# The first 16 projection tiles computed contraction tile by contraction tile, side by side in all PSUM banks

**Profile.** The page is one execution under the profiler, slowest core; times in us unless marked ns, Lnnn a source line. Parts: engine busy times, 40 slices in busy tenths (PEclk is TensorE's granted clock), DMA queues, the critical chain, the costliest instruction groups (busy, mean ns, idle before and its releaser), DMA issues.

```text
span 1635.8 us, 29379 instructions
## 1 busy us (share of the span) xinstructions
PE 1577.1 (96%) x11682; PEld 1363.6 (83%) x11682; DVE 1135.1 (69%) x1815; ACT 726.7 (44%) x1077; POOL 286.3 (18%) x332
## 2 busy tenths in 40 slices
PE   4999988999999999999999999999999999999998
PEld 3998778786888988888996888888888898698887
DVE  5896456475787867887667568885878766755554
ACT  4444433403434354444556444435444445644443
POOL 0441445032400000001025000000000002400000
PEclk9999999999999999999999999999999999999999
DMA  9963100376778838785740588776787662164541
GB/s 375 365 254 129 52 3 4 123 293 237 299 305 330 331 131 333 303 328 234 248 156 2 190 328 336 303 273 231 300 337 295 245 214 104 57 243 161 226 157 62
DMA packets 60453, 363.84 MB, mean 222 GB/s; under 512 B 14016, under 2 KB 14784, under 8 KB 40512
## 3 DMA queue, kind: packets, MB, share of 16 engines
q1 hardware_dynamic: 60352, 362.42, 58.0%
HBM read 361.32 MB, written 1.08 MB: 222 GB/s over the span
## 4 chain that ended last, share of the span: by engine, by line
PE 83%; DVE 8%; DMA 3%; issue 3%; ACT 2%; POOL 1%; SPq 0%; POOLq 0%; DVEq 0%; ACTq 0%
PE psum L913 20%; PE psum L918 11%; PE psum L932 5%; PE psum L933 5%; PE psum L934 5%; PE psum L874 4%; PE psum L1414 2%; PE psum L1089 2%; PE psum L1360 2%; PE psum L1384 2%; PE psum L985 2%; PE psum L1385 1%; PE psum L1386 1%; DMA arena<-in_ada_head 1%; DMA ring<-in_in 1%
## 5 line engine op out<-in xcount | busy, mean ns | idle before, releaser
L2054 DVE TENSOR_TENSOR split<-ring,split 128x2048 fp32r<-128x2048 f32 x100 | 229.3, 2297 | 174.2 <-ACT split L1591 170.8
L913 PE MATMUL psum<-split 128*128 128x512 f32 x1440 | 342.9, 390 | 0.0
L913 PEld LDWEIGHTS psum<-split 128*128 128x128 f32 x1440 | 267.1, 188 | 53.5
L1591 ACT ACTIVATE split<-ring 128x2048 fp32r<-128x2048 f32 x100 | 190.4, 1909 | 175.5 <-DMA ring<-in_up 126.0
L2741 POOL TENSOR_TENSOR scratch<-scratch 128x512 f32<-128x512 f32 x45 | 58.4, 1297 | 771.5 <-ACT scratch L1616 771.5
L918 PEld LDWEIGHTS psum<-split 128*128 128x128 f32 x1440 | 184.6, 191 | 7.0
L918 PE MATMUL psum<-split 128*128 128x256 f32 x1440 | 186.8, 283 | 0.0
L2023 DVE CUSTOM_DVE_ANT_0 arena<-arena,c_row 128x1024 f32<-128x1024 f32 x144 | 167.6, 1220 | 0.0
L932 PE MATMUL psum<-split 128*128 128x512 f32 x400 | 156.3, 391 | 0.0
L933 PE MATMUL psum<-split 128*128 128x512 f32 x400 | 156.2, 391 | 0.0
L934 PE MATMUL psum<-split 128*128 128x512 f32 x400 | 155.6, 389 | 0.0
(11 more groups left out here) (457 smaller groups left out, 3203.0 us busy)
## 6 DMA issues: line engine op xcount, KB each, us to landing
ring<-in_up SPq DMA_DIRECT2D x55, 2048.0 KB, 10.2
arena<-in_ada SPq DMA_DIRECT2D x168, 512.0 KB, 6.4
ring_down<-in_down SPq DMA_DIRECT2D x55, 1024.0 KB, 4.9
ring<-in_in SPq DMA_DIRECT2D x18, 2048.0 KB, 9.5
ring<-in_gates SPq DMA_DIRECT2D x4, 2048.0 KB, 8.8
arena<-in_ada_head SPq DMA_DIRECT2D x4, 1536.0 KB, 17.4
ring_down<-in_w_out SPq DMA_DIRECT2D x3, 2048.0 KB, 11.7
ring<-in_w_out SPq DMA_DIRECT2D x3, 2048.0 KB, 8.9
```

The costliest lines, as they stand in the source:

```text
L913: mm(bank[4 + j], up_hi[:, h, a], h_both[:, kt_].rearrange("p s n -> p (s n)"), start=(kt_ == 0), stop=(kt_ == KD - 1), skip_group_check=True)
L1591: F(up_hi[:, h], ring[:, (g + c) % 2, h * 2048:(h + 1) * 2048], ACT.Copy).then_inc(up_high, 1)
L2054: tt(up_lo[:, h], ring[:, (g + c) % 2, h * 2048:(h + 1) * 2048], up_hi[:, h].bitcast(F32), ALU.subtract).then_inc(up_low, 1)
```

**Starting point.**

| | us |
|---|---|
| median of 3 runs (lowest, highest) | 1640.6 (1638.48, 1647.07) |
| profiled execution | 1637.67 |
| its span in the trace | 1635.8 |
| TensorE matmul busy in the span | 1577.1 (96%) |
| VectorE busy | 1135.1 (69%) |
| ScalarE busy | 726.7 (44%) |
| GpSimd busy | 286.3 (18%) |
| TensorE busy in 0 to 10, 10 to 20, 20 to 30, 30 to 40 us | 0.00, 3.65, 3.92, 8.30 |
| VectorE busy in the same | 0.15, 7.03, 7.51, 7.65 |
| GB/s moved by DMA in the same | 281, 424, 420, 407 |

**Task.**

```python
mod = jax.nn.silu(c) @ w_ada[i] + b_ada[i]              # 6 x 1024 values for the one row c
shift_m, scale_m, gate_m, shift_f, scale_f, gate_f = jnp.split(mod, 6, axis=-1)

h = modulate(rms_norm(x, g_pre_mix[i]), shift_m, scale_m)   # h * (1 + scale) + shift
p = h @ w_in[i]                                             # 1024 x 6912
p_shift, pq, pk_att, pv_att, p_ga, p_gb = _split(
    p, [SHIFT_WIDTH, ATTN_WIDTH, ATTN_WIDTH, ATTN_WIDTH, D_MODEL, D_MODEL])
p_shift = p_shift + mu_shift[i] * (token_shift(p_shift) - p_shift)
...
```

**Modification.** The first 16 tiles are computed together. w_ada's rows and w_in's columns for them arrive by contraction tile: for each k one transfer of two row tiles (1 MB) and one of the weights of k for 16 tiles (1 MB). For each k VectorE does two dot products, GpSimd makes shift and scale from them, ScalarE modulates hT[k] and copies its high part, GpSimd makes the low part, ScalarE copies the high weights and VectorE subtracts for the low ones; TensorE adds the three products of all 16 tiles in eight banks, two tiles to a bank. Tiles 0 to 3 are no longer native. The other tiles go on as before, with other banks for 16 to 19 and other places for the low pieces; 8 of the 16 further dot products stay between the tiles, four come behind the last of them and four into the attention.

```diff
+HEAD = 16
+HEAD_PIECES = KD + 1
...
         def piece_beside(j):
 
-            if j < 2:
-                return NATIVE1 + 1 + j
-            return j + 3 if j >= NATIVE1 else None
+            return j + 3 if j >= 20 else {5: 18, 8: 19, 11: 20, 13: 21, 16: 22}.get(j)
...
+        def source1(j):
+
+            if j < HEAD:
+                return bank[j // 2][:, (j % 2) * S:(j % 2 + 1) * S]
+            return bank[j - HEAD if j < HEAD + 4 else 4 + j % 2][:, 0:S]
...
@@ sync
+            for k in range(KD):
+                wait(sp, apart_used, 2 * (k - 4) + 2)
+                sp.dma_start(ada_pair[k % 4].rearrange("p s n -> p (s n)"), T["ada_head"][k]).then_inc(apart_full[k % 4], 16)
+                if k > 3:
+                    sp.wait_ge(w_low, k - 2)
+                sp.dma_start(kw_raw[k % 4], T["in1_k"][k]).then_inc(kw_full[k % 4], 16)
...
@@ tensor, first_projection
+                def head_product(j, k, w, h):
+
+                    return mm(source1(j), w[k % 2][:, j * P:(j + 1) * P], h[:, k], start=(k == 0 and j % 2 == 0 and w is kw_hi and h is h1_hi),
+                              stop=(k == KD - 1 and w is kw_lo), skip_group_check=True)
+
+                for k in range(KD):
+                    pe.wait_ge(hk_high, k + 1)
+                    if k == 0:
+                        pe.wait_ge(w_high, 1)
+                        for j in range(8, HEAD):
+                            head_product(j, k, kw_hi, h1_hi)
                         pe.wait_ge(ht_dve, 1)
...
+                    pe.wait_ge(w_high, k + 2)
+                    if k == KD - 1:
+                        pe.wait_ge(hk_low, k + 1)
+                        pe.wait_ge(w_low, k + 2)
+                        for j in range(HEAD):
+                            head_product(j, k, kw_hi, h1_hi)
+                            head_product(j, k, kw_hi, h1_lo)
+                            head_product(j, k, kw_lo, h1_hi).then_inc(cm_full, 1)
+                        continue
+                    for j in range(HEAD if k else 8):
+                        head_product(j, k, kw_hi, h1_hi)
+                    pe.wait_ge(hk_low, k + 1)
+                    for j in range(HEAD):
+                        head_product(j, k, kw_hi, h1_lo)
+                    pe.wait_ge(w_low, k + 2)
+                    for j in range(HEAD):
+                        last = head_product(j, k, kw_lo, h1_hi)
+                    last.then_inc(k_done, 1)
+                for j in range(HEAD, len(T1)):
+                    pe.wait_ge(cm_evac, 2 * (j - HEAD) + 2 if j < HEAD + 6 else j - 1)
+                    dst = source1(j)
...
@@ scalar, head
+                for k in range(KD):
+                    if k == 0:
+                        act.wait_ge(kw_full[0], 16)
+                        high_kw(0, slice(HEAD // 2 * P, HEAD * P))
+                    if k == 4:
+                        act.wait_ge(ht_dve, 1)
+                    act.wait_ge(scale_done, k + 1)
+                    f(hT[:, k], hT[:, k], ACT.Identity, bias=mod[:, k:k + 1], scale=mod_scale[:, 0, k:k + 1]).then_inc(h_mod, 1)
+                    act.wait_ge(h_mod, k + 1)
+                    f(h1_hi[:, k], hT[:, k], ACT.Copy).then_inc(hk_high, 1)
+                    if k == 0:
+                        high_kw(0, slice(0, HEAD // 2 * P))
+                        continue
+                    act.wait_ge(kw_full[k % 4], 16 * (k // 4 + 1))
+                    wait(act, k_done, k - 1)
+                    high_kw(k, slice(0, HEAD * P))
...
@@ vector
+                        if j < HEAD and j % 2:
+                            dve.wait_ge(cm_evac, j + 1)
+                            v(tt(pre[:, q % 3], raw[:, q % 3, 0:S], raw[:, q % 3, 1:S + 1], ALU.subtract))
+                            v.settle()
+                        else:
+                            dve.wait_ge(cm_pre, pre_count(q))
                         stt(dest, pre[:, q % 3], PR("mu", j, j + 1), raw[:, q % 3, 1:S + 1], ALU.mult, ALU.add).then_inc(cm_out, 1)
...
-                        if j % 2:
-                            ada_beside(j // 2)
+                        if j % 2 and j > HEAD:
+                            ada_beside((j - HEAD) // 2)
...
+                    for r in {0: (12,), 3: (13, 14, 15)}.get(i, ()):
+                        ada_beside(r)
...
+            for k in range(KD):
+                dve.wait_ge(apart_full[k % 4], 16 * (k // 4 + 1))
+                for s in range(2):
+                    dot(ada_pair[k % 4][:, s], c_row, mod_raw[:, 0, KD * s + k:KD * s + k + 1]).then_inc(apart_used, 1)
+                if k == 0:
+                    for t in range(NT):
+                        dve.wait_ge(ht_full, 3 + t)
+                        last = dve.tensor_copy(hT[:, 4:8, t * P:(t + 1) * P], bank[t].rearrange("p (k n) -> p k n", k=4))
+                    last.then_inc(ht_dve, 1)
+                for p, c in ((1, slice(HEAD // 2 * P, HEAD * P)), (2, slice(0, HEAD // 2 * P))) if k == 0 else ((k + 2, slice(0, HEAD * P)),):
+                    dve.wait_ge(w_high, p)
+                    tt(kw_lo[k % 2][:, c], kw_raw[k % 4][:, c], kw_hi[k % 2][:, c].bitcast(F32), ALU.subtract).then_inc(w_low, 1)
...
@@ gpsimd
+            for k in range(KD):
+                pool.wait_ge(apart_used, 2 * k + 2)
+                two = mod[:, 0:2 * KD].rearrange("p (s k) -> p s k", s=2)[:, :, k]
+                g(tt(two, mod_raw[:, 0, 0:2 * KD].rearrange("p (s k) -> p s k", s=2)[:, :, k], bias_one[:, :, k], ALU.add))
+                g.settle()
+                tt(mod_scale[:, 0, k:k + 1], mod[:, KD + k:KD + k + 1], PR("g_norm", k, k + 1), ALU.mult).then_inc(scale_done, 1)
+                pool.wait_ge(hk_high, k + 1)
+                tt(h1_lo[:, k], hT[:, k], h1_hi[:, k].bitcast(F32), ALU.subtract).then_inc(hk_low, 1)
```

More of the change, by code:

```diff
@@ L242 @@
 FIRST = 4
+ROWS1 = 4 * ADA1_CHUNKS
 ADA_FFNS = 4
@@ L245 @@
 G_MIX1 = 0
[L246 to L249, removed]
+HEAD = 16
+HEAD_PIECES = KD + 1
+PIECES1 = HEAD_PIECES + 38 - HEAD
+G_GATES = G_MIX1 + 6
 G_FFN1 = G_GATES + 8
@@ L405, in build @@
         c_row = arena[:, 22400:23424]
-        ada_head = arena[:, 0:16 * D].rearrange("p (b n) -> p b n", b=16)
+        ada_pair = [arena[:, a:a + 2 * D].rearrange("p (s n) -> p s n", s=2) for a in (0, 2 * D, 18304, 20352)]
+        kw_raw = [ring[:, b // 2, b % 2 * HEAD * P:(b % 2 + 1) * HEAD * P] for b in range(4)]
+        kw_hi, kw_lo = ([split[:, a + 4096 * b:a + 4096 * b + HEAD * P] for b in range(2)] for a in (9216, 11264))
+        bias_one = mod_gate[:, 1:3]
         raw_all = raw[:].rearrange("p a n -> p (a n)")
         h1_hi, h1_lo = (split[:, a:a + 2048].rearrange("p (k n) -> p k n", k=KD) for a in (5120, 7168))
-        piece = [(scratch_split[:, 0:1024], scratch_split[:, 1024:2048]), (scratch_split[:, 2048:3072], row_split[:]), (split[:, 9216:10240], split[:, 16384:17408])]
+        piece = [(split[:, 9216:10240], split[:, 16384:17408]), (scratch_split[:, 0:1024], scratch_split[:, 1024:2048]), (scratch_split[:, 2048:3072], row_split[:])]
         gate_raw = [row[:, j * S:(j + 1) * S] for j in range(4)] + [cos2[:], sin2[:], raw_all[:, 512:512 + S], scratch[:, 2568:2568 + S]]
@@ L443, in build @@
         w_high, w_low, piece_used = sem("w_high"), sem("w_low"), sem("piece_used")
-        head_full = [sem(f"head{b}_full") for b in range(len(HEAD) - 1)]
+        kw_full = [sem(f"kw{b}_full") for b in range(4)]
+        scale_done = sem("scale_done")
+        h_mod = sem("h_mod")
+        hk_high = sem("hk_high")
+        hk_low = sem("hk_low")
+        k_done = sem("k_done")
         apart_full = [sem(f"apart{b}_full") for b in range(4)]
@@ L603, in build @@
                            [cm2[:, j * S:(j + 1) * S] for j in range(16)])
-        KK_SCALED, KK_SQUARED, KK_SUMMED, KK_CLAMPED, KK_ROOT = 13, 14, 17, 19, 20
+        KK_SCALED, KK_SQUARED, KK_SUMMED, KK_CLAMPED, KK_ROOT = 18, 19, 23, 25, 26
         CM_G, CM_2 = len(T1), len(T1) + len(TG)
@@ L618, in low_at, with piece_place, pre_count @@
         def low_at(l, p):
-            return 37 + (PIECES2 + OUT_PIECES) * l + 1 + p
+            return PIECES1 + (PIECES2 + OUT_PIECES) * l + 1 + p
         DONE_MIX1, DONE_FFN1, DONE_A, DONE_MIX2, DONE_B, PER_LAYER_DONE = 0, 4, 7, 10, 14, 10
         def piece_beside(j):
-            if j < 2:
-                return NATIVE1 + 1 + j
-            return j + 3 if j >= NATIVE1 else None
+            return j + 3 if j >= 20 else {5: 18, 8: 19, 11: 20, 13: 21, 16: 22}.get(j)
+        def piece_place(j):
+            c, n = ((j - HEAD) // 4, (j - HEAD) % 4) if j < 36 else (5, j - 36)
+            return G_MIX1 + c, n
+        def pre_count(q):
+            return q // 2 + 1 if q < HEAD else q + 1 - HEAD // 2
+        def source1(j):
+            if j < HEAD:
+                return bank[j // 2][:, (j % 2) * S:(j % 2 + 1) * S]
+            return bank[j - HEAD if j < HEAD + 4 else 4 + j % 2][:, 0:S]
         def ht_count(n, t=1):
@@ L681, in _ @@
         def _(sp):
```

(187 more changed lines are left out.)

21 lines of the change are left out of this document (8 added, 13 removed).

**Predicted.** The head was taken as bound by a loop through VectorE, GpSimd and ScalarE, 8.1 us a round, ending tile 21 at 99.5 us; later waits of 3 to 6 us and perhaps 1 us in the attention accompany 1646 us, range 1635 to 1657.

**Outcome.** The edit cost 0.68% of the run time.

| | before | changed |
|---|---|---|
| median, us (5 runs each) | 1638.48 | 1650.94 |
| lowest to highest, us | 1638.07 to 1647.07 | 1648.69 to 1654.93 |
| span of the profiled execution, us | 1635.8 | 1652.6 |
| granted TensorE clock over that span | 0.999 | 0.990 |

The ratio is 1.0068, with a 95% interval of 1.0046 to 1.0090: the change costs about 12 us. The profiled execution of the changed kernel took 1654.4 us, 3.5 us over its median.

The account below looks back on a forecast made before the run.

Parts of the forecast that it names:

- The mechanism of the head: Head: VectorE's next dots wait behind the low subtraction, so nothing overlaps; 8.1 us a round against 5.8 us on TensorE.
- the loss behind the head: Behind the head: tiles 22 and 23 wait some 3 to 6 us, and dots in the attention add perhaps 1 us.
- the early start: Head: TensorE could start near 17 us, but the slow rounds give this back by tile 21.
- the end of tile 21: After the head: six tiles at 2.9 us from 82 us end at 99.5 us, against 99.43 us before.
- the ring: Head, each k: dots, GpSimd's scale, modulation, high copy, subtraction, then the next dots; 8.1 us a round.
- two copies: Head, each round: two 256-wide copies, priced at 0.8 us.
- The head's end: End of the head: k = 7 is split at 76 us and its 48 products end at 82 us.
- The last subtraction: Head, k = 7: weights split at 76 us, seven rounds of 8.1 us after k = 0 at 19.5 us.
- The waits behind the head: Behind the head: tiles 22 and 23 wait some 3 to 6 us while VectorE works through finished tiles.
- The bunch: Behind the head: VectorE evacuates 16 tiles at up to 0.8 us, with eight extra subtractions and five low pieces.
- The attention's four dots: Attention: four dots placed there add perhaps 1 us.
- The strongest way to the other side: Head: rounds cost 6.5 us through overlapping handovers, and the bunch is hidden; ends near 1628 us; faster by over 0.5%: 0.13.

**Why the prediction was mostly right.**

The forecast was 1646 us in 1635 to 1657, with "within 0.5%" likeliest at 0.52 and "slower" at 0.35. It came to 1650.94 and 0.68% slower: the time lies in the range, and of the three outcomes the second likeliest came. The mechanism of the head was right; the loss behind the head was given too small.

**The main cause: the head's round is a loop through the engines, not TensorE's work, and it takes the early start back.** The forecast said that for each contraction tile k everything waits in a ring: VectorE's two dots, GpSimd's scale, ScalarE's modulation, ScalarE's high copy of the weights issued behind it, VectorE's subtraction, and only then the next dots; 8.1 us against TensorE's 5.8. The trace of the changed kernel shows 8.05 us from high copy to high copy and TensorE idle in between. With the two dots of k + 1 merely put ahead of the subtraction of k, the round fell to 5.80 us, tile 16 began at 64.60 us instead of 82.39, and the kernel fell from 1.0068 to 0.9960 of the time before: some 17.7 us, more than the whole loss. So the sixteen tiles side by side do gain, 0.4% with that order; the order in which VectorE's queue holds its work gave the gain back. The loss itself, some 11 to 12 us, arises behind the head: at the end of tile 21 the two kernels are level (99.84 us against 99.43), at the attention the changed one is 9.5 us behind.

The terms of the ring, as they stand in the forecast (2.4 for the dots, 0.6 for GpSimd and the handovers, 0.8 for two copies, 1.9 and 2.3), add up to 8.0 and not 8.1. The trace has 2.28, 0.59, 0.96, 1.93 and 2.29: only the two copies are off, since they were priced from a row of the copies out of PSUM (382 ns) and not of the modulation and its high part.

**The head's end was right, partly by two errors that cancel.** The forecast put it at 82 us, and tile 16 began at 82.39. The last subtraction was done at 73.8 us, not 76, because two rows and the first weights were ready some 2 us earlier than assumed. But the last 48 products took 8.65 us instead of 5.99, since TensorE had stood 4.39 us waiting for that subtraction and was granted 0.50 of its clock for part of them. For the end of tile 21 the forecast said 99.5 us; it came at 99.84, against 99.43 before the change. TensorE starts products at 15.21 us instead of 26.08, and nothing of that lead is left at tile 21.

**The waits behind the head were sized right, but their cause was only half seen, and more than waits is lost there.** The forecast let tiles 22 and 23 wait 3 to 6 us because VectorE must finish 16 tiles in a bunch. Tile 23 waited 4.4 us and another 1.6 went before the rotation behind tile 21, 6.0 in all. The bunch alone isn't what made it: the low subtraction for tile 23 took 3.76 us beside GpSimd's square of 128x1536, and with the key-norm steps, to which the square belongs, moved to later tiles, it took 1.73 and the waits for low weights shrank to 1.6 us (the kernel then took 1650.05 us, not told apart from 1650.94). From the end of tile 21 to the attention the changed kernel takes 9.1 us more than the kernel before (+0.4 becomes +9.5). The 3 us beyond the waits are what the forecast lacked: tile 23 ran at a reduced clock, 4.6 us instead of 2.9, and TensorE's products for the key norms, 1.0 us, had moved behind it from a place ahead of tile 18; a rest of 0.4 us is not traced. Even with the dots ahead and the key-norm steps moved, this stretch took 58.2 us, against 51.2 before the change.

**The attention's four dots were sized about right.** The forecast gave 1 us; the trace shows 1.4 (+9.5 becomes +10.9). In the last of four steps GpSimd's scaling takes 5.69 us beside three dots, where it took 3.43 us without them. No run moved these dots, so this rests on the trace alone.

**A term that was missing altogether is the clock.** The forecast priced every product at 0.12 us and every pause at its own length. Half clock added 2.7 us to k = 7 and 1.7 us to tile 23. Behind the attention another 5.9 us arise in the profiled execution, where the granted clock is 0.89 and 0.94 in the two stretches from 300 to 340 us and was 1.00 before. How much of those 5.9 us is the clock's is not shown, and they are not all the change's: the profiled execution lies 3.5 us over the median, and nothing there was altered. Why the clock fell there and not before the change is open.

The strongest way to the other side, rounds of 6.5 us because the handovers overlap more than was read, didn't come: the handovers came to what was added up, two small GpSimd instructions of 0.2 us among them.

**What to carry to other kernels.**

When work is pipelined over engines by a loop index, write down each engine's program order for two neighbouring indices and look for a ring that passes through two engines twice: here dots, modulation, high copy, subtraction, next dots. Its length, summed from the rows, is the period, however little each engine is busy; moving one step of the next index ahead of the last step of this one breaks it, and the kernel without it was some 17.7 us faster. A wait that is merely moved can land on something with no slack, as the square's did here. And a pause of TensorE can cost twice, once itself and once in the clock behind it.

**What the runs showed of the hardware.**

A GpSimd square held VectorE's next instruction back until it had ended. The subtraction of 128x1024 that takes 1.2 us elsewhere began 1.4 us into the square, and ended at 109.64 us, 1.1 us after the square's end at 108.56: it ran almost entirely behind it. The Trainium skill, "SBUF — State Buffer", Terms, says of the port pair that the two engines share that it is locked for a whole instruction and that "the loser **fully blocks**"; for the subtraction the trace agrees, with 3.76 us against 1.2. In the 1.4 us before, VectorE ran a dot beside the square in its usual 1.14 us, so not all of the square's recorded time held VectorE. Before the change the same square (81.47 to 85.13 us) held a finishing step of VectorE, 2.89 us instead of 0.4 to 0.8; TensorE then waited 0.3 us for the low piece behind it. The change put the collision where TensorE had no slack.

The granted clock fell to 0.50 within rounds that began after pauses of 2.06 and 2.07 us (48 products in 7.47 us) and after one of 4.39 us (8.65 us), but not after one of 2.13 us (5.99 us); with rounds of 5.80 us and pauses of at most 0.6 us it stayed at 1.00 from 20 to 80 us. The Trainium skill, "TensorE: Matmul & The Clock Gate", Part 1, describes a gate that halves the clock to 1.2 GHz when the engine has been idle; the traces agree on the two levels, and each fall in the head came in a round that began after a pause of 2 us or more. That the pause of 2.13 us brought none shows that the length of one pause doesn't decide it; what does is open.
